# Splitting the weights one unit ahead instead of two in the feed-forward stages

**Profiler page.** The page is one execution under the profiler, slowest core; times in us unless marked ns, Lnnn a source line. Parts: engine busy times, 40 slices in busy tenths (PEclk is TensorE's granted clock), DMA queues, the critical chain, the costliest instruction groups (busy, mean ns, idle before and its releaser), DMA issues.

```text
span 1681.2 us, 40604 instructions
## 1 busy us (share of the span) xinstructions
PE 1589.1 (95%) x16236; PEld 1512.2 (90%) x16236; DVE 708.3 (42%) x1550; ACT 775.5 (46%) x1270; POOL 1077.9 (64%) x548
## 2 busy tenths in 40 slices
PE   6999989799988999999999989999988999899998
PEld 6999989588877999999999976799988987689998
DVE  4332079774546333223331487633331436442200
ACT  5444446733323544454444434654434535455532
POOL 6777846463404877778778752178857853258885
PEclk9999999899999999999999999999999999899999
DMA  6544523300013444454444622055446632225551
GB/s 253 181 173 136 197 88 129 116 13 3 3 53 115 168 174 151 166 200 179 174 144 169 211 105 76 6 184 189 168 116 211 218 129 101 76 95 181 180 196 75
DMA packets 38781, 231.32 MB, mean 138 GB/s; under 512 B 4511, under 2 KB 7680, under 8 KB 17552
## 3 DMA queue, kind: packets, MB, share of 16 engines
q1 hardware_dynamic: 34560, 225.49, 37.9%
q10 hardware_dynamic: 4112, 4.31, 1.3%
HBM read 227.09 MB, written 2.62 MB: 137 GB/s over the span
## 4 chain that ended last, share of the span: by engine, by line
PE 85%; DVE 9%; issue 3%; ACT 2%; POOL 1%; DMA 0%; SPq 0%; DVEq 0%; POOLq 0%; ACTq 0%
PE PS L748 70%; PE PS L747 2%; DVE PS L1875 1%; DVE xl L1680 1%; PE PS L968 1%; PE PS L975 1%; DVE ktmp L1918 1%; PE PS L983 1%; DVE score L2090 1%; PE PS L1345 1%; POOL wlo L702 1%; ACT whi L2448 1%; DVE prnb L2370 1%; DMA raw<-w_f_in_in 0%; PE PS L1007 0%
## 5 line engine op out<-in xcount | busy, mean ns | idle before, releaser
L702 POOL TENSOR_TENSOR wlo<-raw,whi 128x1024 fp32r<-128x1024 f32 x472 | 1031.3, 2205 | 543.3 <-ACT whi L2448 507.6
L748 PE MATMUL PS<-xh,whi 128*128 128x272 f32 (+1 forms) x2336 | 680.0, 291 | 31.4 <-POOL wlo L702 19.3
L748 PE MATMUL PS<-xl,whi 128*128 128x272 f32 (+1 forms) x2336 | 673.4, 288 | 0.0
L748 PE MATMUL PS<-xh,wlo 128*128 128x272 f32 (+1 forms) x2336 | 672.5, 288 | 0.0
L2448 ACT ACTIVATE whi<-raw 128x1024 fp32r<-128x1024 f32 x472 | 458.7, 981 | 408.8 <-PE PS L748 364.2
L748 PEld LDWEIGHTS PS<-xh,whi 128*128 128x128 f32 x2336 | 445.7, 191 | 40.2 <-issue 22.9
L748 PEld LDWEIGHTS PS<-xl,whi 128*128 128x128 f32 x2336 | 447.1, 191 | 0.4
L748 PEld LDWEIGHTS PS<-xh,wlo 128*128 128x128 f32 x2336 | 447.3, 191 | 0.0
L748 PE MATMUL PS<-hid_h,whi 128*128 128x272 f32 (+1 forms) x960 | 275.8, 287 | 10.6 <-POOL wlo L702 10.6
L748 PE MATMUL PS<-hid_h,wlo 128*128 128x272 f32 (+1 forms) x960 | 275.6, 287 | 0.0
L748 PE MATMUL PS<-hid_l,whi 128*128 128x272 f32 (+1 forms) x960 | 274.6, 286 | 0.0
(11 more groups left out here) (381 smaller groups left out, 1620.6 us busy)
## 6 DMA issues: line engine op xcount, KB each, us to landing
raw<-w_f_in_in SPq DMA_DIRECT2D x88, 1024.0 KB, 4.8
raw<-w_f_dn_in SPq DMA_DIRECT2D x64, 704.0 KB, 4.0
raw<-w_b_ff_in SPq DMA_DIRECT2D x32, 1024.0 KB, 4.8
raw<-w_rk_k_in SPq DMA_DIRECT2D x4, 1024.0 KB, 4.8
raw<-w_rk_r_in SPq DMA_DIRECT2D x4, 1024.0 KB, 4.8
raw<-w_rk_v_in SPq DMA_DIRECT2D x4, 1024.0 KB, 4.8
raw<-w_rk_o_in SPq DMA_DIRECT2D x4, 1024.0 KB, 4.9
raw<-w_at_q_in SPq DMA_DIRECT2D x4, 1024.0 KB, 5.0
```

Source lines behind the costliest of these rows:

```text
L702: nc.gpsimd.tensor_tensor(wlo[U % SPL][:, part], raw[U % RAW][:, part], whi[U % SPL][:, part].bitcast(F32), ALU.subtract).then_inc(s_lo, 1)
L748: mm(out, a, b, start=start and n == 0, stop=stop and n == 2, **kw)
```

**Starting point.**

| | before |
|---|---|
| median of 3 runs | 1677.74 us |
| lowest, highest | 1674.43, 1682.97 us |
| the profiled execution, own time | 1682.97 us |
| its span | 1681.2 us |
| PE busy | 1589.1 us (95%) |
| GpSimd busy | 1077.9 us (64%) |
| ScalarE busy | 775.5 us (46%) |
| VectorE busy | 708.3 us (42%) |
| mean granted TensorE clock | 0.970 |

**Reference program.**

```python
def swiglu(h, w_in, w_out):
    gate, up = jnp.split(h @ w_in, 2, axis=-1)
    return (jax.nn.silu(gate) * up) @ w_out
...
for i in range(DEPTH):
    h = h + 0.5 * swiglu(rms_norm(h, g[0]), ffn_w_in[i, 0], ffn_w_out[i, 0])
    ...
    h = h + 0.5 * swiglu(rms_norm(h, g[2]), ffn_w_in[i, 1], ffn_w_out[i, 1])
...
hn = rms_norm_2(h, norm_ffn_g)
hid = jnp.square(jax.nn.relu(jnp.einsum('bsd,df->bsf', hn, w_ff1)))
h = h + jnp.einsum('bsf,fd->bsd', hid, w_ff2)
```

**Change tried.** In the swiglu input stages ScalarE's body for unit u was: wait for the gate, sigmoid of u, hi of unit u+2, hid_h of u-1. It becomes: hi of unit u+1, (root in unit 0), wait for the gate, sigmoid of u, hid_h of u-1. So hi of unit u+2 follows hid_h of u-1, at the head of the next pass, where it stood ahead of it. The loop now covers the last 20 units in five passes, instead of four passes between two units and four that were written out. The last unit of a pass takes the width 2048 for its hi, also where it is the first unit of the down stage (1408 columns are used). The second down unit is split after that, ahead of the last hid_h. In b_ff1 hi of u+2, which stood ahead of the squares of u, follows them in the same way, and VectorE waits for the whole of unit 0 before it starts rms. The number of whi and wlo buffers is 2 as before. The helper turns runs the first units straight (here two) and the rest in a loop of four units a pass.

```diff
--- before.py
+++ after.py
@@ -2420,9 +2420,9 @@
                     low(hid2_l[:, o], hidf2[:, u % 2, :, :].rearrange("p m n -> p (m n)"), hid2_h[:, o], s_hlo2)
                 for k, u in enumerate(us):
                     U, G = U0["b_ff1"] + u, G0["b_ff1"] + u
+                    dve.wait_ge(s_unit, val(2 * (U + 1), i, 8))
                     if u == 0:
                         rms("ff", SEQ)
-                    dve.wait_ge(s_unit, val(2 * (U + 1), i, 8))
                     v.scalar_tensor_tensor(act2[:, u % 2, :, :], PS[:, bank(G):bank(G) + 2, 0:SEQ], 0.0,
                                            rstd[:, 0:SEQ].unsqueeze(1).broadcast_to([128, 2, SEQ]),
                                            ALU.max, ALU.mult).then_inc(s_free, 1)
@@ -2484,18 +2484,18 @@
                     f(hid_h[:, o], PS[:, hbank(u), 0:n], ACT.Copy).then_inc(s_hhi, 1)
 
                 def body(us, i):
+                    us = list(us)
                     for u in us:
+                        w = last_width(name, u) if u == us[-1] else UW[name]
+                        hi(U0[name] + u + 1, i, 4, w)
+                        if u == 0:
+                            root(fn, n)
                         act.wait_ge(s_gate, val(hb + u + 1, i, 4))
                         f(sig[:, u % 2, 0:n], PS[:, hbank(u), 0:n], ACT.Sigmoid).then_inc(s_sig, 1)
-                        hi(U0[name] + u + 2, i)
                         if u >= 1:
                             high(u - 1, i)
-                hi(U0[name] + 1)
-                root(fn, n)
-                body(range(2), None)
-                with step.loop((FC - 6) // 4, 0) as i:
-                    body(range(2, 6), i)
-                body(range(FC - 4, FC), None)
+                turns(step, FC, 4, 0, body, 2)
+                hi(U0[fn + "_dn"] + 1)
                 high(FC - 1, None)
 
             def residual(name, n, w, units, norm, split, done=0):
@@ -2902,17 +2902,17 @@
 
             def ff1(us, i):
                 for u in us:
-                    hi(U0["b_ff1"] + u + 2, i)
+                    hi(U0["b_ff1"] + u + 1, i, 4, 2048)
+                    if u == 0:
+                        root("ff", SEQ)
                     act.wait_ge(s_free, val(G0["b_ff1"] + u + 1, i, 4))
                     step.do(f(hidf2[:, u % 2, :, :], act2[:, u % 2, :, :], ACT.Square))
                     o = slice(2 * u * SEQ, 2 * u * SEQ + 2 * SEQ) if i is None else bass.ds(i * (8 * SEQ) + 2 * u * SEQ, 2 * SEQ)
                     f(hid2_h[:, o], act2[:, u % 2, :, :].rearrange("p m n -> p (m n)"), ACT.Square).then_inc(s_hf2, 1)
-            hi(U0["b_ff1"] + 1)
-            root("ff", SEQ)
             ff1(range(4), None)
             with step.loop(3, 4) as i:
                 ff1(range(4, 8), i)
-            for u in range(1, 16):
+            for u in range(16):
                 hi(U0["b_ff2"] + u + 1)
```

**After the run.** Change in run time: +0.76%.

The changed kernel took 1691.5 us (median of 7 runs, 1686.52 to 1701.23) against 1682.97 us of the kernel before (7 runs, 1674.43 to 1688.3): ratio 1.0076, 95% interval 1.005 to 1.0101. It is slower by three quarters of a per cent. The medians of these 7 runs each differ by 8.5 us, which is 0.5%; the ratio goes with the larger set on record, 31 runs of the changed kernel with a median of 1694.8 us. The profiled spans differ by 8.4 us (1689.6 against 1681.2). The mean granted clock of TensorE is 0.972 after against 0.970 before, so the clock is not the cause of the loss.

The account below looks back on a forecast made before the run. The prediction took TensorE alone to bound the feed-forward stages, busy in all of 78.00 us. It added 4.5 us for down stages and 2.6 for b_ff1 to 1677.7, giving 1684.8, rounded to 1685 us, range 1676 to 1698.

Parts of the forecast that it names:

- Inside the swiglu input stages nothing is lost: Swiglu input units: weights ready about 5.3 us after a unit's end, wanted after 6.0, so 0.7 us to spare.
- The start of the down stages: First down unit lasts only 4.1 us, so the second one's weights come about 1.1 us late; four stages, 4.5 us.
- The fourth down stage: Counted like the other down stages: the second down unit's weights about 1.1 us late, within 4.5 us for four.
- The forecast wait at the second down unit: Head of each down stage: the second unit's split weights arrive about 1.1 us late.
- The start of b_ff1: Unit 0: variance, root and reciprocal, 2.8 us, now follow the whole unit, so unit 2 starts about 2.6 us late.
- Afterwards the slack returns: b_ff1 after its late unit 2: chain about 5.4 us against units of 5.64, just in time, no further loss.
- The loop's jumps, the named way to 1695 us: ScalarE's jump between hid_h and split: if it costs 1.2 us, twenty jumps add 10 us; no chance of its own.
- the spare 0.7 us: Swiglu units: the time left between weights ready at about 5.3 us and TensorE wanting them after 6.0.
- The sum: Whole kernel: 1677.7 + 4.5 (down stages) + 2.6 (b_ff1) = 1684.8, rounded to 1685 us.
- The chances: Whole kernel: 0.07 faster, 0.48 same, 0.45 slower.

Follow-up runs that it names:

- the swiglu part alone: The diff of swiglu_in applied to the kernel before, ff1 on ScalarE and VectorE left as before; 1689.24 us (12 runs), ratio 1.0040 (1.0017 to 1.0064).
- the b_ff1 part alone: The changed kernel with swiglu_in of the kernel before, so only b_ff1 is changed; 1688.67 us (12 runs), ratio 1.0034 (1.0014 to 1.0055).

**Why the kernel became slower, and where the prediction was off.**

The main cause: TensorE now waits for split weights where the down stages begin and at unit 2 of b_ff1, where it did not wait before, and it waits longer in the fourth down stage. Putting back only the order at these edges, with the later split kept everywhere else, gave 1684.85 us against 1684.09 of the kernel before, ratio 1.0006 (0.9985 to 1.0027); the whole change stood at 1.0076 (1.005 to 1.0101). That kernel also had the last four swiglu units written out again; that this makes no measurable difference was tried by itself, the other way round (those units as a fifth pass of the loop in the kernel before: ratio 1.0007).

**Inside the swiglu input stages nothing is lost: right for three of the four.** The prediction laid the new chain end to end from the end of one unit (copy to hid_h, half split, GpSimd's subtraction: 5.3 us) and held it against the 6.0 us that TensorE works on the next unit. In the changed kernel the stretch from 60 to 138 us is busy for all of its 78.00 us, with 625 matmuls as before. The split was moved behind another step, but not behind its deadline. The prediction took 6.0 us for all four stages, though; the last one, f3_in, has 256 tokens and units of 5.71 us. There the pass heads are late by a little, 0.4 us over 20 units.

**The start of the down stages: right in its mechanism, too small in size.** The down unit has 33 matmuls, 4.1 us, and 5.3 is more than that. 1.1 us was forecast for each; the loss is 1.5 us at each of three stages (9.86 us from the last up tile to the first result, 8.35 before). The chain had the forecast length: from the last unit's end at 148.18 us, as VectorE sees it, to TensorE's restart at 153.52 it is 5.34 us. The time to hide it was too long by 0.2 us: TensorE had begun the first down unit at 147.98 already. And its second matmul after the wait started 0.23 us behind the first instead of 0.125.

**The fourth down stage: mis-sized.** It was put at 1.1 us like the others, and its waits grew by 2.6 (13.2 against 10.6). Behind f3_in stands a serial chain that the other stages do not have: VectorE works out the angles for the second block, ScalarE takes two sines of them, and only then splits further down weights. The chain begins once the last hid_h and hid_l are there; it now starts 3.75 us after the last up tile (1238.60 less 1234.85) instead of 3.15 (1235.40 less 1232.25), 0.60 us later. And VectorE met GpSimd's subtraction there. These are the first two steps of the angles and the subtraction beside them, in the changed kernel:

```profile
1238.60 1.62 DVE L2218 CAST posf<-posi 128x256 f32<-128x256 int32 x1
1240.26 0.98 DVE L2219 TENSOR_SCALAR ang<-posf,freq 128x256 f32<-128x256 f32 x1
...
1237.70 3.40 POOL L702 TENSOR_TENSOR wlo<-raw,whi 128x1024 fp32r<-128x1024 f32 x2 [2.34 <-ACT whi L2448]
```

and the same in the kernel before, where GpSimd was through at 1234.71:

```profile
1235.40 0.29 DVE L2218 CAST posf<-posi 128x256 f32<-128x256 int32 x1
1235.72 0.35 DVE L2219 TENSOR_SCALAR ang<-posf,freq 128x256 f32<-128x256 f32 x1
...
1231.35 3.36 POOL L702 TENSOR_TENSOR wlo<-raw,whi 128x1024 fp32r<-128x1024 f32 x2 [2.33 <-ACT whi L2448]
```

The cast takes 1.62 us instead of 0.29 and the scaling 0.98 instead of 0.35. GpSimd's first subtraction (2.38 us) ends at 1240.08, the second at 1241.10; the two VectorE steps end at 1240.22 and 1241.24, each 0.14 us behind one of them. With the swiglu part alone they again took 1.62 and 0.98 us, and with the edges back, where GpSimd ended at 1239.88, the cast took 0.74 from 1239.30 on and the scaling 0.35. That is 1.96 us lost in the two steps, and 0.60 + 1.96 is the 2.6 us of longer waits. TensorE's restart behind the chain moved by the same 2.6 us, from 14.26 us after the last up tile to 16.84. The forecast wait at the second down unit is there too, 0.5 us, but this longer one stands behind it. The Trainium skill has the mechanism on its page "SBUF — State Buffer", in the section "SBUF: two separate sides": VectorE in a two-port mode and GpSimd take one port pair as an exclusive lock for a whole instruction, and the other engine is blocked meanwhile. The ends of the rows above agree with it; no run shows which mode the two steps ran in. No run kept the order and took away the meeting alone, so the split of the 2.6 us into its two parts rests on the rows.

**The start of b_ff1: right.** The prediction said that variance, root and the reciprocal of 1.75 us now follow the whole of unit 0, and that unit 2 would start 2.6 us late. The profile shows a wait of 2.4 us there, and the rectifier of unit 2 comes 2.7 us later in its row (8.38 against 5.70 us behind that of unit 1).

**"Afterwards the slack returns": wrong in b_ff1.** It was laid out as 5.4 us of chain against 5.64 of unit, just in time (the terms named, 0.69, 1.1, 1.06 and 2.38, add up to 5.2). In the changed kernel the units take up to 5.83 and 5.77 us at two places of every four, instead of 5.71, 0.5 us in all. The chain measures up to 5.46 us: rectifier at 1547.00, split at 1548.79, GpSimd at 1549.99, its first half done at 1552.46. The unit lasts 5.71 us, but TensorE had begun on it at 1546.68, 0.32 us ahead of that rectifier, so 5.39 us are left to hide the chain and there is no slack. It is not the jump of ScalarE's loop: from rectifier to split it takes 1.79 us at the head of a pass (1547.00 to 1548.79) and 1.78 within one (1541.30 to 1543.08). What differs between the units is GpSimd, which starts 0.08 us behind the end of the half split at some and 0.16 at others and needs about 2.45 us instead of 2.40 at one unit of four. Why is open.

**The loop's jumps, the named way to 1695 us: they hardly matter.** The prediction asked what 1.2 us a jump would cost. Where the jump lies between hid_h and the split, these two start 0.50 us apart instead of 0.29 in f0_in and 0.43 instead of 0.28 in f3_in, so it costs about 0.2 us. That fits in the spare 0.7 us of f0_in; in f3_in, with less to spare, the 0.4 us lost at the pass heads agree with it, though no run of its own shows it. The last four swiglu units in a fifth pass, with the order unchanged, gave ratio 1.0007 (0.9986 to 1.0028).

**The sum.** Forecast were 4.5 us for four down stages and 2.6 for b_ff1, 7.1 in all. The traces show 3 x 1.5 = 4.5 at three down stages, 2.6 at the fourth, 0.4 inside f3_in, and 3.2 in b_ff1 (with the b_ff1 part alone, from its first norm matmul to the last output tile, against before), together 10.7 us or 0.6%. The measured ratios say 0.40% for the swiglu part alone (0.17 to 0.64), 0.34% for the b_ff1 part alone (0.14 to 0.55) and 0.76% for both (0.5 to 1.0). So the direction and both places were right. The terms that fell short were the down stages, above all the fourth, and the slack of b_ff1, put at nothing. Of the 6.5 us between 1685 and the 1691.5 measured, 5.3 are no error of these terms: the median of the kernel before was 1677.7 us in the three runs that the sum began with and 1683.0 in seven. The chances, 0.48 for the same and 0.45 for slower, left the direction nearly open; it came out slower, clear of the interval.

**What to carry to other kernels.**

Where a producer of weights is moved behind another step, lay out its whole chain from the event that frees the buffer to the consumer's need, and hold it against the time of each kind of unit, not the usual one: a chain of 5.3 us is free behind units of 6.0 and costs 1.5 behind one of 4.1. Count the time to hide it from TensorE's own start on the covering unit: here that lay 0.2 to 0.3 us ahead of the first step that other engines took on the unit before. The costs sit at the stage edges, where the next unit is shorter (down stages) or the first result is late (the norm in b_ff1), and units that are written out there can take another order than those in the loop. Then look at what else stands in the shifted place: a serial chain on another engine passes the delay on, and an engine that used to be done in time may now run into it.

**What the runs showed of the hardware that was not expected.**

- VectorE's cast from int32 and its scaling, both in SBUF, took 1.62 and 0.98 us instead of 0.29 and 0.35 beside GpSimd's subtractions, and each ended 0.14 us after one of these.
- What may be the same meeting shows in b_ff1, with no wait of TensorE for it: VectorE's subtraction hid_l (both inputs in SBUF, 128x512) takes 0.68 to 0.76 us at three of four units and about 1.9 at the fourth before, and mostly 1.8 to 2.0 at three of four after. VectorE's busy time from 1500 to 1590 us goes from 26.40 to 34.23 us.
- A back jump on ScalarE cost 0.2 us between two activations where it stood on the path (hid_h and the split), though each pass of the loop is 24 us long, and nothing that shows in b_ff1.
- TensorE showed no gap over several passes of its loop in f0_in: 78.00 us of 78.00 busy.
- At the start of f3_in TensorE's granted clock was 0.50, the lower of its two levels, from 1112 to 1114 us in the kernel before, behind a wait of 2.4 us, and 1.00 at the same place in the changed one (1115 to 1117 us), behind a wait of 2.6. TensorE gained 1.5 us there, of which it gave back 0.8 in a new wait for VectorE at unit 2. That is one reason why the two profiled spans differ by 8.4 us and the losses add up to 10.7.
